# Ten ring buffers and five rounded copies in place of eleven and four, and rounding five chunks ahead

## The chip, the cores and the metric

One Trainium2 chip, eight NeuronCores of two dies. All eight cores run the same program on their own rows of data; nothing passes between them. The metric is the device time of the slowest core, in microseconds.

## What is computed

Two layers of a streaming encoder. Each layer is feed-forward, mixer, feed-forward, each between two RMS norms:

```python
def _swiglu(x, w_gate, w_up, w_down):
    return (jax.nn.silu(x @ w_gate) * (x @ w_up)) @ w_down

def _layer(h, ...):
    h = h + 0.5 * _rmsnorm(_swiglu(_rmsnorm(h, g[0]), f1g, f1u, f1d), g[1])
    m, ... = _mixer(_rmsnorm(h, g[2]), ...)   # w_in, pool / window attention / conv, gates, w_branch, w_out
    h = h + _rmsnorm(m, g[3])
    h = h + 0.5 * _rmsnorm(_swiglu(_rmsnorm(h, g[4]), f2g, f2u, f2d), g[5])
```

The model width is 1024, the feed-forward width 2816. Each core has 128 rows (frames), some of them and in layer 0 another 64 "halo" rows computed only so that its neighbours' data need not be fetched. Every core therefore reads all weights, 195 MB in float32.

## The kernel before

**Chunks.** The weights come as a stream of 186 chunks of 1 MB (128 partitions x 2048 float32), in the order of use. A feed-forward phase has 33 chunks (22 for gate and up, in blocks of four, the last block of two; 11 for the down projection), a mixer phase 27. The six phases start at chunks 0, 33, 60, 93, 126 and 153. In a feed-forward phase a block `j` has its last gate chunk at `gate_end` and its last up chunk at `up_end` (`block_chunks`).

**Three stages for every chunk.** SyncE (SP) loads it into one of `NR` buffers `raw` (L264). ScalarE (ACT) rounds it to fp32r into one of `NHI` buffers `w_hi` (`his`, L834). VectorE (DVE) subtracts: `w_lo = raw - w_hi` (`los`, L1115), written in place over `raw`. TensorE (PE) then multiplies, for four weight tiles of 128 rows each: x_hi and x_lo by w_hi (L400), x_hi by w_lo (L411), and in layer 0's first phases the halo rows by both (L420). When a chunk is through, `chunk_used` counts up.

**What releases what.** SP may load chunk c when chunk c-NR is used. ACT may round chunk c when it has landed and chunk c-NHI is used. DVE follows ACT's `hi_made`, PE follows `hi_made` and `lo_made`.

**How far ahead.** ACT and DVE run fixed programs, in which rounding and subtracting are put between the other work by `his(n + AHEAD)` and `los(n + AHEAD)`: "go on up to the chunk before n + AHEAD, then do what chunk n's result needs". In a block of a feed-forward phase:

```python
his(gate_end + AHEAD)              # ACT; then SiLU of the block (L961), and midt of the block before
los(gate_end + AHEAD)              # DVE; in the halo phase then sum_g (L1230), which silu_h (L968) needs
los(up_end + (AHEAD if halo else MID_LO))   # DVE; then mid (L1241), and in the halo phase mid_h (L1251)
his(c_end - 2 + AHEAD)             # ACT in y_stat, ahead of the seam's first square (L894)
los(c_end + SEAM_LO[PHASES[p]])    # DVE in add_y, ahead of y_gain (L1174)
```

**Seams.** Between two phases TensorE has nothing to multiply until the new h is there. The order of the work is: ACT squares the two halves of the result (L894, L901, with a table load between) and takes the root (L905); DVE makes y_gain (L1174), the reciprocal (L1177) and h (L1180); PE turns h (L458); ACT and DVE make x_hi and x_lo; PE begins the first chunk. Meanwhile PE does `WARM` matmuls that nobody reads (L429). In the first phase a block's mid and mid_h are turned by PE (L511, L518) after the second chunk of the following block; PE waits there for both.

Of the kernel before, what the change touches and what calls it, by code (L numbers as in the profile page):

```python
# [66 lines left out]
CHUNK_AT = np.concatenate([[0], np.cumsum([k * c * P for k, c in CHUNK_SHAPES])]).tolist()  # L67


NR, NHI = 11, 4  # L70


AHEAD, MID_LO = 4, 3
SEAM_LO = {"ffn": 2, "mix": 1}

WARM, FIRST_WARM = 10, (8, 9, 2, 3)
# [1489 lines left out]
```

## Time and profile before

| | |
|---|---|
| median of 3 runs (lowest, highest) | 674.65 us (673.11, 735.55) |
| the profiled execution, its own time | 669.98 us |
| its span on the slowest core (8 cores) | 667.8 us (666.1 to 667.8) |
| TensorE busy / VectorE busy / ScalarE busy | 98% / 82% / 72% of the span |
| weight queue's share of the 16 DMA engines | 87.5% |
| granted TensorE clock, mean by core | 0.997 to 0.999 |

The profile is of one execution, on core 3, the slowest. Times in it are microseconds from the first instruction of that core. The weight queue's share is over the whole span; stages differ.

### The profile page before, as it was taken

To read this page: it belongs to the slowest core of one execution; us is meant where nothing else is said; L and a number is where in the kernel's file an instruction comes from. 1 tells how busy PE (TensorE), PEld (TensorE's weight loads), DVE (VectorE), ACT (ScalarE), POOL (GpSimd) and SP (SyncE) were. 2 spreads that over 40 slices of the span, in tenths; PEclk is the share of its full clock that TensorE was granted. 3 is DMA by queue.
4 is the path that set the end of the run, shared out by engine and by line. 5 is a ranking of instruction groups with operands and counts; after the bars stand their busy time and mean duration, and the time that the engine had idled before them with its cause. 6 is when DMAs were issued, how large, how long until landed. Compare 5 with 4: busy or idle time off the path is not lost.

```text
span 667.8 us, 8530 instructions; the slowest of 8 cores (666.1 to 667.8 us)
## 1 busy us (share of the span) xinstructions
PE 656.3 (98%) x3397; PEld 538.2 (81%) x3397; DVE 546.6 (82%) x479; ACT 480.0 (72%) x504; POOL 61.6 (9%) x89
## 2 busy tenths in 40 slices
PE   8999999999999999999999999999999999999996
PEld 6788889888787887788888788888787877888885
DVE  3688676645879779999998799897799799999984
ACT  4976546444696597897777797776888677987772
POOL 1513200000170000100000100000520000000000
PEclk9999999999999999999999999999999999999999
DMA  8999998666379979999999999999999999999950
GB/s 240 328 337 329 324 331 284 217 211 231 127 217 332 339 242 274 349 291 337 342 344 341 337 325 342 348 339 347 326 339 339 346 339 322 341 344 346 346 189 31
DMA packets 30167, 200.58 MB, mean 300 GB/s; under 512 B 4480, under 2 KB 4640, under 8 KB 6432
## 3 DMA queue, kind: packets, MB, share of 16 engines
q1 hardware_dynamic: 28016, 196.46, 87.5%
q0 software_dynamic: 2112, 3.58, 1.8%
q8 instruction: 27, 0.44, 0.3%
q14 instruction: 12, 0.10, 0.1%
HBM read 198.71 MB, written 1.54 MB: 300 GB/s over the span
## 4 chain that ended last, share of the span: by engine, by line
PE 80%; DVE 8%; DMA 5%; ACT 3%; issue 2%; SPq 1%; DVEq 0%
PE ps L400 42%; PE ps L411 21%; PE ps L420 9%; DMA raw<-weights 5%; DVE w_lo L1115 4%; PE ps L511 1%; ACT w_hi L834 1%; PE ps L458 1%; PE ps L682 1%; DVE y_gain L1174 1%; PE ps L679 1%; PE ps L714 1%; ACT w_hi L929 1%; DVE mid_both L1379 0%; DVE silu_both L1381 0%
## 5 line engine op out<-in xcount | busy, mean ns | idle before, releaser
L1115 DVE TENSOR_TENSOR w_lo<-raw,w_hi 128x2048 fp32r<-128x2048 f32 x183 | 415.3, 2297 | 62.8 <-ACT w_hi L834 62.3
L834 ACT CAST w_hi<-raw 128x2048 fp32r<-128x2048 f32 x183 | 346.3, 1915 | 83.6 <-PE ps L411 40.8
L400 PE MATMUL ps<-w_hi,x_hi 128*128 128x512 f32 (+1 forms) x576 | 212.9, 383 | 0.6 <-ACT w_hi L929 0.5
L400 PE MATMUL ps<-w_hi,x_lo 128*128 128x512 f32 (+1 forms) x576 | 208.3, 375 | 0.0
L411 PE MATMUL ps<-w_lo,x_hi 128*128 128x512 f32 (+1 forms) x576 | 144.9, 376 | 0.2 <-DVE w_lo L1115 0.2
L400 PEld LDWEIGHTS ps<-w_hi,x_hi 128*128 128x128 f32 x576 | 108.0, 188 | 22.1 <-ACT w_hi L929 1.6
L400 PEld LDWEIGHTS ps<-w_hi,x_lo 128*128 128x128 f32 x576 | 108.5, 188 | 18.4
L411 PEld LDWEIGHTS ps<-w_lo,x_hi 128*128 128x128 f32 x576 | 102.8, 188 | 20.8 <-DVE w_lo L1115 1.4
L400 PE MATMUL ps<-w_hi,midt_hi 128*128 128x512 f32 x176 | 68.9, 392 | 0.0
L400 PE MATMUL ps<-w_hi,midt_lo_t 128*128 128x512 f32 x176 | 68.6, 390 | 0.0
L289 POOL PARTITION_BROADCAST g_row<-sc x12 | 14.0, 1166 | 399.7 <-DVE h L1180 290.6
L411 PE MATMUL ps<-w_lo,midt_hi 128*128 128x512 f32 x176 | 47.1, 390 | 0.0
L411 PEld LDWEIGHTS ps<-w_lo,midt_hi 128*128 128x128 f32 x176 | 33.0, 188 | 6.9
L400 PEld LDWEIGHTS ps<-w_hi,midt_hi 128*128 128x128 f32 x176 | 33.1, 188 | 6.8
L400 PEld LDWEIGHTS ps<-w_hi,midt_lo_t 128*128 128x128 f32 x176 | 33.1, 188 | 6.7
L420 PE MATMUL ps<-w_hi,x_halo 128*128 128x512 f32 (+1 forms) x112 | 28.1, 375 | 0.2 <-DVE x_halo L1151 0.2
L420 PE MATMUL ps<-w_lo,x_halo 128*128 128x512 f32 (+1 forms) x112 | 27.9, 374 | 0.0
L420 PEld LDWEIGHTS ps<-w_hi,x_halo 128*128 128x128 f32 x112 | 20.0, 188 | 4.4 <-DVE x_halo L1151 0.7
L420 PEld LDWEIGHTS ps<-w_lo,x_halo 128*128 128x128 f32 x112 | 20.1, 188 | 3.8
L961 ACT ACTIVATE silu_both<-ps,stat 128x512 f32<-128x512 f32 (+1 forms) x24 | 15.6, 652 | 9.7 <-PE ps L411 9.5
L855 ACT ACTIVATE x_hi<-ps,prm 128x128 fp32r<-128x128 f32 x48 | 13.1, 384 | 12.9 <-PE ps L458 12.9
L1241 DVE SCALAR_TENSOR_TENSOR mid_both<-ps,stat,silu_both 128x512 f32<-128x512 f32 (+1 forms) x24 | 16.9, 703 | 6.6 <-PE ps L411 5.6
(203 smaller groups left out, 542.8 us busy)
## 6 DMA issues: line engine op xcount, KB each, us to landing
raw<-weights SPq DMA_DIRECT2D x185, 1024.0 KB, 15.4
raw<-weights SPq DMA_DIRECT2D x4, 256.0 KB, 6.4
h<-x_main SPq DMA_DIRECT2D x1, 512.0 KB, 4.4
att<-k_ext POOLq DMA_DIRECT2D x4, 128.0 KB, 5.4
vx<-v_ext POOLq DMA_DIRECT2D x2, 256.0 KB, 10.1
o_kvp<-kvp POOLq DMA_DIRECT2D x2, 256.0 KB, 8.5
o_y<-h SPq DMA_DIRECT2D x2, 256.0 KB, 2.4
hh<-x_halo SPq DMA_DIRECT2D x1, 256.0 KB, 6.3
```

The source lines that it names most:

```text
L289: pool.partition_broadcast(g_row[:, n * BANK:(n + 1) * BANK], at).then_inc(g_spread, 1)
L400: pe.matmul(out, xs(part, k), column(hi, c, k, cols), start=first and part == 0, stop=False)
L411: mm = pe.matmul(out, xs(0, k), column(lo, c, k, cols), start=False, stop=last)
L420: mm = pe.matmul(out, xs(k), column(part, c, k, cols), start=first and is_hi, stop=last and not is_hi)
L458: t = pe.transpose(bank(b, P, k * P), tile_of(h, 2 * pair + k), ident[:, :])
L511: t = pe.transpose(bank(6, P, i * P), mid[j % 2][:, i * P:(i + 1) * P], ident[:, :])
L679: pe.matmul(ps[32 * j:32 * j + 32, 2 + t, S_EXT:S_EXT + P], qt[u][:, t * P + 32 * j:t * P + 32 * j + 32], kx[u][:, j * P:(j + 1) * P], sta ...
L834: act.copy(w_hi[c % NHI][:, 0:n], raw[c % NR][:, 0:n]).then_inc(hi_made, 1)
L855: x = act.mul(x_hi[:, k * P:(k + 1) * P], ps[:, b, i * P:(i + 1) * P], g_col(s, k))
L961: act.activation(silu_t[j % 2][:, 0:w], ps[:, 2 * (j % 2), 0:w], ACT.Silu, scale=st(X_IV + s)).then_inc(silu_done, 1)
L1115: dve.tensor_tensor(w_lo[c % NR][:, 0:n], raw[c % NR][:, 0:n], w_hi[c % NHI][:, 0:n].bitcast(F32), ALU.subtract).then_inc(lo_made, 1)
L1241: dve.scalar_tensor_tensor(mid[j % 2][:, 0:w], ps[:, 2 * (j % 2) + 1, 0:w], st(X_IV + s), silu_t[j % 2][:, 0:w], ALU.mult, ALU.mult).then_ ...
```

## The change

Four numbers change. There are ten `raw` buffers in place of eleven and five `w_hi` in place of four, which together take the same memory (each is 8 KB a partition). `AHEAD` goes from 4 to 5 and `MID_LO` from 3 to 4, so every `his` and `los` with one of them goes one chunk further than before. `SEAM_LO`, and the calls with a plain chunk number (such as `his(c0 + C_CX + 2)` at the halo's seam), stay. As AHEAD and NHI grow together, the cast that ends a `his(n + AHEAD)` still waits for the same `chunk_used >= n`.

```diff
-NR, NHI = 11, 4
-
-
-AHEAD, MID_LO = 4, 3
+NR, NHI = 10, 5
+
+
+AHEAD, MID_LO = 5, 4
 SEAM_LO = {"ffn": 2, "mix": 1}
```

## Rows read from the trace of the kernel before

**Rows 1.** The page: the chain that ended last, by engine

```profile
PE 80%; DVE 8%; DMA 5%; ACT 3%; issue 2%; SPq 1%; DVEq 0%
```

**Rows 2.** Waits, longest first: engine, line, releaser: us in total, times, longest

```profile
PEld ps L400 <- ACT w_hi L929: 1.6, 4, 0.9
...
PEld ps L411 <- DVE w_lo L1115: 1.4, 4, 0.6
```

**Rows 3.** The load queue's own waits (SP)

```profile
SPq L264 <- PE ps L411: 392.4, 138, 6.7
SPq L264 <- PE ps L420: 167.2, 37, 16.0
```

**Rows 4.** Busy time by stretch: us, five engines, PEclk, DMA share, GB/s

```profile
170.00:276.00 106.00, 104.91 (x651) 84.96 (x650) 90.74 (x98) 80.79 (x107) 16.68 (x21) 1.00 0.81 262
276.00:373.00 97.00, 96.79 (x462) 80.36 (x462) 90.11 (x66) 76.72 (x67) 2.61 (x4) 1.00 0.98 333
373.00:472.00 99.00, 99.00 (x472) 82.16 (x470) 87.28 (x64) 77.17 (x68) 2.57 (x4) 1.00 1.00 339
```

**Rows 5.** Timeline, ACT, start of the first phase: start, us, instruction [idle before]

```profile
26.23 1.92 ACT L834 CAST w_hi<-raw 128x2048 fp32r<-128x2048 f32 x1 [0.23 <-DMA raw<-weights]
...
31.22 0.72 ACT L968 ACTIVATE silu_h<-sum_g,stat 64x512 f32<-64x512 f32 x1 [0.24 <-DVE sum_g L1230]
31.85 3.70 ACT L834 CAST w_hi<-raw 128x2048 fp32r<-128x2048 f32 x2
...
36.35 1.91 ACT L834 CAST w_hi<-raw 128x2048 fp32r<-128x2048 f32 x1 [0.19 <-DMA raw<-weights]
```

**Rows 6.** Timeline, DVE, the same stretch

```profile
30.45 0.68 DVE L1230 TENSOR_TENSOR sum_g<-ps,low_g 64x512 f32<-64x512 f32 x1
33.77 4.49 DVE L1115 TENSOR_TENSOR w_lo<-raw,w_hi 128x2048 fp32r<-128x2048 f32 x2 [2.65 <-ACT w_hi L834]
...
39.56 0.74 DVE L1251 SCALAR_TENSOR_TENSOR mid_h<-sum_u,stat,silu_h 64x512 f32<-64x512 f32 x1
```

**Rows 7.** Timeline, PE, the same stretch: the turning of mid_h

```profile
40.84 0.46 PE L518 MATMUL ps<-ident,mid_h 64*128 64x64 f32 x4
```

**Rows 8.** Timeline, ACT, the seam at chunk 126 and after it

```profile
466.32 1.92 ACT L834 CAST w_hi<-raw 128x2048 fp32r<-128x2048 f32 x1 [1.18 <-DMA raw<-weights]
468.14 0.58 ACT L894 ACTIVATE square<-ps 128x512 f32<-128x512 f32 x1
...
470.94 0.30 ACT L905 ACTIVATE stat<-stat 128x1 f32<-128x1 f32 x1
...
494.89 1.90 ACT L834 CAST w_hi<-raw 128x2048 fp32r<-128x2048 f32 x1 [0.67 <-DMA raw<-weights]
```

**Rows 9.** Timeline, ACT, the seam at chunk 93: its first square

```profile
370.66 0.60 ACT L894 ACTIVATE square<-ps 128x512 f32<-128x512 f32 x1 [0.75 <-PE ps L411]
```

**Rows 10.** Timeline, DVE, the seam at chunk 126

```profile
471.86 0.16 DVE L1177 RECIPROCAL stat<-stat 128x1 f32<-128x1 f32 x1
```

**Rows 11.** Timeline, PE, the seam at chunk 126

```profile
469.78 2.43 PE L429 MATMUL ps<-x_hi 128*128 128x512 f32 x10
472.60 1.63 PE L458 MATMUL ps<-ident,h 128*128 128x128 f32 x8 [0.40 <-DVE h L1180]
```

**Rows 12.** Timeline, PE, the first and the last matmuls of the program

```profile
1.45 3.78 PE L429 MATMUL ps<-midt_hi 128*128 128x512 f32 x8 [1.45 <-DVE midt_hi L1397]
...
660.80 1.07 PE L411 MATMUL ps<-w_lo,midt_hi 128*128 128x512 f32 x4
```

**Rows 13.** Busy time by stretch, after the last matmul (columns as in rows 4)

```profile
664.00:668.00 4.00, 0.00 (x0) 0.00 (x0) 1.22 (x4) 0.00 (x0) 0.00 (x0) 0.59 0.35 131
```

**Rows 14.** Timeline, DVE, the seam at chunk 60, mixer to feed-forward

```profile
270.18 6.68 DVE L1115 TENSOR_TENSOR w_lo<-raw,w_hi 128x2048 fp32r<-128x2048 f32 x3
...
276.85 1.28 DVE L1174 TENSOR_TENSOR y_gain<-ps,g_row 128x512 f32<-128x512 f32 x2
```

**Rows 15.** Timeline, ACT, the same seam

```profile
276.96 0.19 ACT L901 ACTIVATION_READ_ACCUMULATOR square<-ps 128x1 f32 x1
```

## The prediction

> **What bounds the kernel now.** I read the page's chain first: TensorE is 80% of the work that ended last, the transfers 5% [rows 1]. The list of waits then says what TensorE waits for: on rounded weights 1.6 us and on low parts 1.4 us in the 667.8 us span, four times each [rows 2]. So at present TensorE is almost never short of a prepared chunk, and a fifth prepared copy has next to nothing to save there. The chip's other limit is the load stream. All 175 loads that need a slot waited for TensorE to free one (138 + 37) [rows 3]: the ring is always full of loads under way or landed. By stretch the transfer engines are 0.81 busy in the first mixer, up to 276 us, and 0.98 to 1.00 busy from there to 472 us [rows 4]. In that later stretch loads come one after another at the engines' own pace, 333 to 339 GB/s or 3.1 us for a chunk of 1.05 MB, and TensorE, which uses up 33 chunks in 97 us there (2.9 us each, its seam included), eats slowly into what has landed. The seams, where TensorE has only dummy matmuls, and the start are where a late engine shows, so I read their timelines, ACT first.
>
> **What the change does in a steady stretch.** AHEAD, MID_LO and NHI grow together, so ACT and DVE run the same program at the same moments with chunk c+1 where chunk c stood. That adds no instruction and moves none against TensorE: 0. What it costs is landing time, twice. A cast needs its chunk one chunk sooner. And with ten slots chunk n is issued when chunk n+1 was before, so in a busy stream it takes that chunk's place and lands when n+1 landed. The pace: chunk 127 was cast at 466.32, the moment it landed, chunk 136 at 494.89 likewise [rows 8] (casts are in chunk order, and the last before the seam's square is 126 + 1). That is 28.57/9 = 3.17 us a chunk. So a cast slot loses about 6.3 us of cover against landing. While the stream isn't saturated the cover is ample; I cost that at nothing, and where it is gone is the seam below.
>
> **The start.** Here the lead must be made in the open. Before the first low_g ACT casts chunks 3 and 4, in the new kernel 5 too. Chunk 4 landed by 26.23 and chunk 7 by 36.35, where ACT had waited for them [rows 5], 3.37 us a chunk, so chunk 5 lands at about 29.6. Cast 1.91, low part 2.29: from 31.5 DVE is busy until 33.8, and sum_g, which began at 30.45 [rows 6], begins there, 3.35 later. ACT's silu_h waits for it (31.22 becomes 34.6) and two casts follow silu_h: of 5 and 6 from 31.85 before, of 6 and 7 from 35.2 now. Their low parts ran from 33.77 for 4.49 to 38.26, and mid_h ended at 40.30, 2.04 after them. Now the low parts run from 37.1 to 41.6, and mid_h ends at 43.6. TensorE turned mid_h at 40.84 [rows 7]; it will wait until 43.6, about 2.7 us. Bounds: 1.7, if chunk 5 has already landed when cast 4 ends; 3.3, if nothing covers the delay. After it the next blocks have slack of over 2 us on mid_h (a turn comes two whole chunks after mid can begin), so I take **+2.7** once.
>
> **The seam at chunk 126.** This is the largest term. ACT's `his(c_end - 2 + AHEAD)` ahead of the square L894 now includes chunk 128. The old cast of 127 already waited for its landing and the square followed at 468.14 [rows 8]. New 128 lands where old 129 did, 466.32 + 2 x 3.17 = 472.7; cast 1.92, so the square starts at 474.6, 6.5 later. The square's chain to the root ended 3.1 us after its start and is unchanged: 477.7. The old reciprocal ran at 471.86 [rows 10], held a little by DVE's own low part; the new one comes some 0.4 after the root, at 478.1. So h, and with it the turn at 472.60 [rows 11], come **+6.2** later. Queued behind that cast on ACT are both squares and the root, behind these DVE's y_gain and h, and for h TensorE. Bounds from the pace: with 2.9 us a chunk 5.7, with 3.4 us 6.7. Before the seam the late casts hold SiLU and mid of the last full block too, by a us or so; TensorE is then closer to the seam's end and that wait is inside the 6.2. At the seam at 93 the third chunk is 95, landing where 96 did: by the same pace 31 chunks before 466.32, at 368.1, cast by 370.0, and the square there begins at 370.66 [rows 9]. It just fits, 0.
>
> **The clock after that wait.** The dummy matmuls at this seam end at 469.78 + 2.43 = 472.2 [rows 11]; with the wait TensorE stands idle for 6.6 us. In the old trace the last matmuls end at 661.9 [rows 12], and the mean granted clock of 664 to 668 us is 0.59 [rows 13], so most of that stretch is at the half level (1.2 GHz in place of 2.4): an idle stretch of this size has room for the fall. What work costs that begins at the half level is seen at the program's start: eight dummy matmuls took 3.78 us [rows 12] where ten took 2.43 [rows 11], of which eight would be 1.94, so 1.84 more. I add **+2.0**, that rounded up for the turns of h, which come first; bounds 0 (the clock may stand through a wait inside the program) and 2.5 (a slow burst a third longer). The Trainium skill (TensorE: Matmul & The Clock Gate, HAM oscillation) says that a long wait for a transfer between bursts of matmuls lets the clock fall, so that the next burst begins slow; a rule against this change. By it the sum below is +10.3, by granted clocks of this trace inside the span alone, all full, it would be +8.3. No run here shows it yet.
>
> **What is saved.** At the two mixer-to-feed-forward seams SEAM_LO stays, so of three low parts before y_gain (6.68 us, 270.18 to 276.86) one has been made earlier. y_gain's halves ran at 276.85 for 1.28 [rows 14]; the second needs only the second square, there at 277.15 [rows 15], and could end 0.3 sooner: **-0.6** for both, 0 at least. The halo's seam at 33 keeps its plain limits: nothing.
>
> **The sum.** 2.7 + 6.2 + 2.0 - 0.6 = +10.3 us. Made against the profiled execution: span 667.8 to 678.1, its own time 669.98 to 680.3. The median shown is 674.65, 4.7 above the profiled execution, so I predict 674.65 + 10.3 = **685.0 us**, 1.5% more. With all low bounds 1.7 + 5.7 + 0 - 0.6 = +6.8 (681.5), with all high ones 3.3 + 6.7 + 2.5 = +12.5 (687.2).
>
> **Rivals.**
> *The ring is deep enough.* The landing is hidden at the seam: if chunks 127 to 129 come at 2.7 us or the stream has caught up earlier, the cast of 128 ends before the square may begin. For it: before, ACT waited only 1.18 us there [rows 8]. Against: the share of 1.00 for 99 us [rows 4]. It would leave 2.7 - 0.6 = +2.1: 676.8.
> *Faster.* TensorE's waits on prepared weights go away with the longer lead. All of them are 3.0 us [rows 2], most at the start, where no lead exists yet; with 0.6 at the seams -3.6: 671. A gain of 2% has no row that could hold it.
> *Slower by over 2%: the stream itself is slower than in the profile.* The runs without a profile are 3.1 and 4.7 us longer than the profiled one. If that is the stream, every landing after about 290 us slips: from chunk 71 to 129 there are 58 chunks, so 3% more a chunk, 0.09 us, puts the seam at 126 5.4 us later, and the seam at 93, which now just fits, into the chain as well. That is +10.3 + 5.4 = +15.7: 690.4. It passes 2% (13.5 us) from 1.8% on, 3.2/58 = 0.055 us a chunk. Against it: engines already at 1.00 in the profile.
> *It does nothing.* The start's mid_h has cover that I don't see, and the landing fits: 674.65 within 1.
>
> **How the numbers follow.** Forecast 0.55; deep ring 0.15; slower stream 0.21; nothing 0.05; faster 0.04. The likeliest is 685.0, its own range 681.5 to 688. For eight in ten the range goes to the deep ring's 676.8 and most of the slower stream: 676 to 692. Over 2% is about what a measurement of this kernel can tell from no change: faster 0.02, within 0.76, slower 0.22.
>
> **What would show it.** In the new profile: TensorE's L518 at about 43.6 with some 2.7 us idle before; at the seam at 126 a cast ending just before L894, itself released by a load, and some 6 to 7 us of idle time ahead of L458; a granted clock under 1 right after; more waits of ACT's casts on loads, with hardly any more TensorE waits on w_hi or w_lo; three seams (33, 60, 93) as long as before or shorter. The forecast is wrong if the casts late in the third feed-forward phase don't wait for landings, or if waits of TensorE on w_lo appear inside a phase.

## The result and the profile after

| | before | changed |
|---|---|---|
| median of 4 runs each (lowest, highest) | 674.44 us (673.11, 735.55) | 683.0 us (681.17, 695.09) |
| the profiled execution, its own time | 669.98 us | 683.36 us |
| its span on the slowest core (8 cores) | 667.8 us (666.1 to 667.8) | 681.3 us (677.1 to 681.3) |
| granted TensorE clock, mean by core | 0.997 to 0.999 | 0.990 to 0.994 |

The ratio is 1.0113, 95% interval 1.0091 to 1.0136: the changed kernel is 6 to 9 us slower. The two profiled executions stand further apart, 13.4 us, because that of before was 4.5 us below its own median (on two other chips its median is 670 us); why is open. On some chips a stretch of an execution runs at a granted clock of 0.81, which makes it some 20 us longer; ratios are made without such executions where a kernel has others, and where it has none the text says so.

The profile after is that of core 6. The page's chain gives TensorE less and the transfers more than [rows 1]:

```profile
PE 75%; DMA 11%; DVE 6%; ACT 4%; issue 2%; SPq 1%; DVEq 0%; ACTq 0%
```

The list of waits of the changed kernel (engine, line, releaser: us in total, times, longest) and the line of before that answers to its first:

```profile
ACT w_hi L834 <- DMA raw<-weights: 44.9, 37, 3.2
...
PE ps L458 <- DVE h L1180: 6.0, 2, 5.1
...
PEld ps L400 <- ACT w_hi L922: 1.1, 2, 0.9
```

```profile
ACT w_hi L834 <- DMA raw<-weights: 13.8, 12, 2.6
```

ACT's casts wait for landings three times as often. TensorE's longest wait is for h, 5.1 us at the seam at 126; on prepared chunks it waits as little as in [rows 2].

**Where the time went.** chunk_used counts up when TensorE has finished a chunk, and the trace holds the moment on every core. The table has the time between such moments as a mean over the eight cores, before and after. "Wait at 126" runs from the end of chunk 125 to the first turn of h (L458), "chunk 126" from there to the end of that chunk. On core 6 chunk 125 ended at 477.11 and L458 began at 484.46, so 7.35.

| stretch | before | changed | difference | predicted |
|---|---|---|---|---|
| start: chunks 4 to 6 | 14.65 | 18.12 | +3.47 | +2.7 |
| seams at 60 and 153 together | 13.71 | 13.22 | -0.49 | -0.6 |
| seam at 93 | 6.61 | 7.16 | +0.55 | 0 |
| chunks 94 to 125 | 89.99 | 91.93 | +1.94 | inside the 6.2 |
| wait at 126 | 2.44 | 8.00 | +5.56 | +6.2 |
| chunk 126 | 4.40 | 5.87 | +1.47 | +2.0 |
| chunks 127 to 152, 34 to 59 | 178.24 | 177.83 | -0.41 | 0 |
| mean span of the cores | 666.89 | 678.94 | +12.05 | +10.3 |

**The start.** Timelines (start, us, instruction, idle before) of ACT, DVE and PE on core 6; they answer to [rows 5 to 7]:

```profile
29.71 1.92 ACT L834 CAST w_hi<-raw 128x2048 fp32r<-128x2048 f32 x1 [0.47 <-DMA raw<-weights]
```

```profile
33.87 0.68 DVE L1230 TENSOR_TENSOR sum_g<-ps,low_g 64x512 f32<-64x512 f32 x1
...
42.97 0.74 DVE L1251 SCALAR_TENSOR_TENSOR mid_h<-sum_u,stat,silu_h 64x512 f32<-64x512 f32 x1
```

```profile
34.60 1.20 PE L420 MATMUL ps<-w_hi,x_halo 128*128 128x512 f32 x4 [1.29 <-DVE sum_g L1230]
...
42.40 0.66 PE L511 MATMUL ps<-ident,mid_both 128*128 128x128 f32 x4 [1.16 <-DVE mid_both L1241]
43.77 0.46 PE L518 MATMUL ps<-ident,mid_h 64*128 64x64 f32 x4 [0.71 <-DVE mid_h L1251]
```

Chunk 5 is cast at its landing, sum_g begins after its low part at 33.87, mid_h ends at 43.71. TensorE waits there as foretold, but first for something the prediction left out: the halo matmuls L420 write over the bank that sum_g still has to read, and wait 1.29 us for it. On core 3 the clock fell as well. Busy time by stretch (columns as in [rows 4]; the clock is the third number from the end):

```profile
42.00:44.00 2.00, 1.56 (x8) 1.31 (x9) 2.00 (x2) 0.00 (x0) 0.00 (x0) 0.87 0.96 303
44.00:46.00 2.00, 2.00 (x6) 1.52 (x6) 0.65 (x2) 2.00 (x2) 0.00 (x0) 0.50 1.00 322
46.00:48.00 2.00, 2.00 (x9) 1.59 (x8) 2.00 (x1) 1.07 (x2) 0.00 (x0) 0.77 0.99 348
```

That core took 19.28 us for chunks 4 to 6; core 5 took 17.03. The wait for sum_g is there on five of the eight cores, those for mid_both and mid_h (about 1.2 and 0.7 us) on all.

**The seams at 93 and 126 and chunk 114.** ACT on core 6, to be held against [rows 8, 9]:

```profile
372.98 1.91 ACT L834 CAST w_hi<-raw 128x2048 fp32r<-128x2048 f32 x1 [0.82 <-DMA raw<-weights]
374.80 0.59 ACT L894 ACTIVATE square<-ps 128x512 f32<-128x512 f32 x1
...
478.38 1.91 ACT L834 CAST w_hi<-raw 128x2048 fp32r<-128x2048 f32 x1 [1.69 <-DMA raw<-weights]
480.19 0.58 ACT L894 ACTIVATE square<-ps 128x512 f32<-128x512 f32 x1
```

Both squares now stand right behind a cast that began when its chunk landed (95 and 128). TensorE, against [rows 11], and its turn of a mid in chunk 114:

```profile
441.87 0.66 PE L511 MATMUL ps<-ident,mid_both 128*128 128x128 f32 x4 [1.89 <-DVE mid_both L1241]
...
476.93 2.43 PE L429 MATMUL ps<-x_hi 128*128 128x512 f32 x10
484.46 1.97 PE L458 MATMUL ps<-ident,h 128*128 128x128 f32 x8 [5.10 <-DVE h L1180]
486.08 2.06 PE L400 MATMUL ps<-w_hi,x_hi 128*128 128x512 f32 x4
```

And the clock on core 6, by stretch:

```profile
443.00:445.00 2.00, 2.00 (x11) 2.00 (x11) 1.53 (x1) 1.66 (x1) 0.00 (x0) 0.50 1.05 356
...
482.00:487.00 5.00, 2.54 (x10) 2.20 (x11) 3.69 (x11) 3.06 (x13) 1.22 (x2) 0.67 0.98 342
487.00:489.00 2.00, 2.00 (x6) 1.53 (x5) 1.25 (x6) 1.74 (x6) 1.68 (x4) 0.50 0.93 324
...
491.00:493.00 2.00, 2.00 (x10) 1.65 (x9) 2.00 (x2) 2.00 (x2) 1.91 (x2) 1.00 0.88 288
```

After 5.1 us of idle time L458 takes 1.97 us where it took 1.63 [rows 11], and the first four matmuls of chunk 126 take 2.06 where ten dummies, at 1.00, took 2.43.

### The profile page after: what moved, and what is told of

Same layout as the page of the kernel before. It is cut to its first block, busy times and chain, and to the rows that moved or that the text cites. A ratio compares the mean times of both kernels' runs of the same rounds, so it can differ in the third digit from the quotient of the medians.

```text
span 681.3 us, 8529 instructions; the slowest of 8 cores (677.1 to 681.3 us)
## 1 busy us (share of the span) xinstructions
PE 659.6 (97%) x3397; PEld 542.2 (80%) x3397; DVE 548.7 (81%) x479; ACT 479.4 (70%) x504; POOL 69.6 (10%) x89
## 4 chain that ended last, share of the span: by engine, by line
PE 75%; DMA 11%; DVE 6%; ACT 4%; issue 2%; SPq 1%; DVEq 0%; ACTq 0%
PE ps L400 39%; PE ps L411 19%; DMA raw<-weights 11%; PE ps L420 8%; DVE w_lo L1115 2%; ACT w_hi L834 2%; PE ps L511 1%; PE ps L458 1%; PE ps L682 1%; PE ps L429 1%; PE ps L679 1%; PE ps L714 1%; DVE mid_both L1379 0%; DVE silu_both L1381 0%; DVE mid_both L1382 0%
## 5 line engine op out<-in xcount | busy, mean ns | idle before, releaser
L400 PEld LDWEIGHTS ps<-w_hi,x_hi 128*128 128x128 f32 x576 | 109.4, 191 | 20.7 <-ACT w_hi L922 1.1
L400 PEld LDWEIGHTS ps<-w_hi,x_lo 128*128 128x128 f32 x576 | 110.0, 191 | 18.8
L420 PE MATMUL ps<-w_hi,x_halo 128*128 128x512 f32 (+1 forms) x112 | 28.2, 376 | 1.5 <-DVE sum_g L1230 1.3
L420 PE MATMUL ps<-w_lo,x_halo 128*128 128x512 f32 (+1 forms) x112 | 27.9, 374 | 0.0
L420 PEld LDWEIGHTS ps<-w_hi,x_halo 128*128 128x128 f32 x112 | 19.9, 188 | 6.0 <-DVE sum_g L1230 1.7
L420 PEld LDWEIGHTS ps<-w_lo,x_halo 128*128 128x128 f32 x112 | 20.1, 188 | 3.8
L1213 DVE TENSOR_TENSOR midt_lo_t<-ps,midt_hi 128x512 fp32r<-128x512 f32 (+1 forms) x24 | 15.4, 641 | 7.6 <-ACT midt_hi L938 7.6
```

Source lines behind the costliest of these rows:

```text
L400: pe.matmul(out, xs(part, k), column(hi, c, k, cols), start=first and part == 0, stop=False)
L420: mm = pe.matmul(out, xs(k), column(part, c, k, cols), start=first and is_hi, stop=last and not is_hi)
L1213: dve.tensor_tensor(midt_lo_t[:, cols], ps[:, 6, 0:FFN_BLOCKS[j]], midt_hi[:, cols].bitcast(F32), ALU.subtract).then_inc(midt_lo_made, 1)
```

## Experiments

Two theories. **A, landings:** a cast waits for its chunk to land, because the ring of ten and the longer lead have used up about two landings of cover (the time between a chunk's landing and its cast). **B, order:** the casts and low parts that were moved ahead hold up urgent work on ACT and DVE, loaded or not. The clock has its own pair of theories, told in the expectations. All figures by stretch are means over the eight cores, as above.

| kernel | start | 94 to 125 | wait at 126 | chunk 126 | 127 to 152 | ratio to before (interval) |
|---|---|---|---|---|---|---|
| ring10_copies5 | 14.65 | 89.98 | 4.07 | 4.95 | 87.99 | 1.0049 (1.0028, 1.007) |
| lead4_start | 14.65 | 90.06 | 6.62 | 5.84 | 98.64 | medians 697.4 and 670.07 us |
| lead4_seam | 17.47 | 90.42 | 2.93 | 4.60 | 90.99 | 1.0147 (1.0125, 1.0168) |
| warm20 | 17.22 | 90.40 | 6.98 | 4.38 | 87.71 | 1.0116 (1.0097, 1.0135) |
| after_again | 17.30 | 90.19 | 7.47 | 5.75 | 98.83 | 1.0419 (1.0384, 1.0454) |
| start_warm | 14.65 | 90.21 | 7.38 | 4.37 | 87.70 | 1.0067 (1.005, 1.0084) |
| ring9_lead4 | 14.65 | 90.37 | 6.87 | 5.47 | 98.68 | 1.0385 (1.0364, 1.0407) |
| lead3b | 15.27 | 90.02 | 2.21 | 4.40 | 96.94 | 1.0291 (1.0271, 1.0311) |
| half_loads | 17.65 | 90.00 | 2.21 | 4.40 | 87.70 | 1.0024 (1.0003, 1.0045) |
| delay4 | 14.65 | 89.97 | 6.02 | 6.00 | 87.80 | 1.0062 (0.9983, 1.0142) |
| delay4_warm | 14.77 | 89.98 | 6.76 | 4.25 | 87.96 | 1.0047 (1.0027, 1.0066) |
| mid_lo3, cores 0 to 5 | 17.82 | 90.00 | 8.79 | 6.34 | 87.71 | 691.65 and 697.36; before 673.37 us |

The first four ran on a second chip, the next four on a third (before there: 670.07 and 669.93 us), the three after them on a fourth, the last on a fifth.

**ring10_copies5: the buffers without the lead.**

```diff
-AHEAD, MID_LO = 5, 4
+AHEAD, MID_LO = 4, 3
```

> Ten ring buffers and five rounded copies, but AHEAD and MID_LO stay at 4 and 3: the buffers of the change without its longer lead. Theory A (landings: each chunk lands one place later with ten buffers, and the lead asks for one chunk more, each worth 3.15 us at the seam at chunk 126): half of the seam's wait. From the end of chunk 125 to the first turn of h, 2.4 us before and 8.0 us in the changed kernel (means over the cores), takes about 5.0 us; no loss at the start (chunks 4 to 6 in 14.65 us as before, not 18.1); little clock loss at the seam; the whole +3 us, ratio 1.004. Theory B (the lead: earlier casts and low parts stand in ACT's and DVE's order ahead of urgent work, the ring's length doesn't matter): nothing at the seam, 2.4 us, ratio 1.000.

ACT at the seam, on its core 3:

```profile
469.19 1.92 ACT L834 CAST w_hi<-raw 128x2048 fp32r<-128x2048 f32 x1 [0.67 <-DMA raw<-weights]
471.01 0.58 ACT L894 ACTIVATE square<-ps 128x512 f32<-128x512 f32 x1
```

The order of before, with one buffer less, already makes the square stand behind a landing: 1.6 us more wait (4.07 against 2.44) and 0.55 in chunk 126. 0.0049 x 670 is 3.3 us, what A gave, and a little under half of the change's loss; B gave none. The wait itself was expected longer (5.0): on three cores chunk 127 landed early enough for 3.0 to 3.2.

**lead4_start and lead4_seam: the lead undone at one place.** `early` is 1 in the halo phase's first block, in four calls:

```diff
-his(gate_end + AHEAD)
+his(gate_end + AHEAD - early)     # likewise his(up_end ...), los(gate_end ...), los(up_end ...)
```

> The changed kernel, but block 0 of the first phase keeps a lead of 4 in its four calls (gate and up, his and los). Theory A and B: chunks 4 to 6 take 14.65 us again in place of 18.1, with no wait of TensorE for sum_g or mid_h; the third to sixth phases as in the changed kernel; 3.5 us less than that, ratio to before about 1.006. Rival (the start's wait only moves to block 1, whose low_g then waits for casts of chunks 8 and 9 that land at 40 to 46 us): the gain is eaten between chunks 6 and 14, ratio 1.010 or more.

The start is settled: 14.65 us on all cores, and TensorE's turns follow without a wait:

```profile
39.35 0.60 PE L511 MATMUL ps<-ident,mid_both 128*128 128x128 f32 x4
39.88 0.46 PE L518 MATMUL ps<-ident,mid_h 64*128 64x64 f32 x4
```

Nothing of it is given back up to chunk 32. Landing and order are not told apart there, as the edit undoes both, and the changed kernel's trace has both: on core 6 the casts of chunks 4 and 5 wait 2.14 and 0.47 us for landings, and the added cast itself takes 1.92. The whole time says nothing about the start: in the profiled execution the clock stood at 0.81 after the seam at 126, on all cores, until some 647 us, and in each of the other five at least four cores have a mean clock of about 0.95 or less.

```profile
480.00:640.00 160.00, 160.00 (x793) 133.12 (x793) 133.46 (x120) 115.45 (x124) 17.88 (x13) 0.81 0.90 300
```

The other place:

```diff
-his(c_end - 2 + AHEAD)
+his(c_end - 3 + AHEAD)
```

> The changed kernel, but the cast call ahead of the seams' squares goes one chunk less far (at the seam at 126 the square waits for the cast of chunk 127, no longer of 128). Theory A: the wait goes down by one landing, 3.1 us, so from the end of chunk 125 to the first turn of h 4.9 us in place of 8.0, and TensorE's idle time is short enough that less of the 1.5 us of half clock in chunk 126 is paid: 3.1 to 4.6 us less than the changed kernel, ratio to before 1.005 to 1.007. Theory B (it is the cast's own time that stands in the way): only 1.9 us less, 6.1 us, ratio 1.0085.

The wait at 126 goes down by 3.7 to 4.5 us (2.93, against 6.62 in lead4_start on the same chip and 7.47 on the third), more than a cast's own 1.9. But chunks 127 to 152 take 90.99 us in place of 87.7. ACT and PE of core 0 in that mixer:

```profile
505.44 1.92 ACT L834 CAST w_hi<-raw 128x2048 fp32r<-128x2048 f32 x1 [0.87 <-DMA raw<-weights]
...
508.99 0.37 ACT L1028 COPY d_t<-ps 128x256 f32<-128x256 f32 x1
```

```profile
509.42 0.65 PE L664 MATMUL ps<-d_t,wp 64*64 64x128 f32 x8 [2.37 <-ACT d_t L1028]
```

The stream is still behind; the lead now meets a landing at the next latency-bound step, d_t, and TensorE waits there. In each of the last three feed-forward phases it also costs 0.4 us, as block 0's mid comes later. So nothing was won: a miss of the total that speaks for A, since a wait for landings moves on until the stream has caught up.

**warm20: the clock at the seam.**

```diff
-keep_warm(WARM)
+keep_warm(WARM + (20 if s == 4 else 0))
```

> The changed kernel with 20 more dummy matmuls (4.6 us) at the seam at chunk 126 alone, while TensorE would wait for h. Clock theory (the clock falls because TensorE stands idle for 5 us, and the turns of h and chunk 126 then run at half clock): from the first turn of h to the end of chunk 126 4.4 us as before, not 5.9; granted clock 1.00 there; the wait itself unchanged at 8.0 us; 1.5 us less than the changed kernel, ratio about 1.009. Rival (chunk 126 is long because its low part comes late): still 5.9 us, ratio 1.011.

TensorE at the seam on its core 1:

```profile
473.77 6.96 PE L429 MATMUL ps<-x_hi 128*128 128x512 f32 x30
481.04 1.63 PE L458 MATMUL ps<-ident,h 128*128 128x128 f32 x8 [0.30 <-DVE h L1180]
```

L458 is back to 1.63 us and chunk 126 to 4.38: the 1.5 us were the clock. The ratio, 1.0116 in place of 1.009, doesn't show them; why is open, as the changed kernel without the dummies didn't run on that chip. The mean span of the cores, 673.06 us against 666.89 before on the first chip, does come to 1.009. On three cores TensorE has no idle time left before L458, so the dummies, and not h, set the wait there (6.62 to 6.68).

**after_again and start_warm.**

> The changed kernel once more, beside the kernel before on the chip that runs the others of this group. In the runs so far the granted clock, after TensorE's idle time at the seam at chunk 126, came back to 1.00 in the profile of the changed kernel, but stood at 0.81 from there to 640 us on all eight cores in the kernel with the shorter lead at the start. Theory C1 (that lower level belongs to the idle time itself, on some chips): 98 us for chunks 127 to 152 in place of 87.7, ratio about 1.04. Theory C2 (it belongs to that one kernel's timing): 87.7 us, from the end of chunk 125 to the first turn of h 7 to 8 us, chunks 4 to 6 in 17 to 18 us, ratio 1.011 to 1.014.

Theory C1 on this chip: on core 0 the clock goes from 1.00 to 0.81 at the seam.

```profile
280.00:470.00 190.00, 189.31 (x904) 157.29 (x903) 169.66 (x121) 144.91 (x123) 5.20 (x8) 1.00 0.99 338
...
480.00:640.00 160.00, 159.15 (x788) 132.42 (x789) 134.36 (x127) 114.74 (x129) 19.00 (x14) 0.80 0.91 297
```

By the cores' mean clocks (0.95 on at least four of eight) all six executions of the changed kernel were like this on the third chip, none of eleven of the kernel before; so there the change costs 4.2%, and not 1.1%.

> The changed kernel with both edits: a lead of 4 in the four calls of the first block, and 20 more dummy matmuls at the seam at 126. Theory A and the clock theory: the two add up. Chunks 4 to 6 14.65 us; the wait at the seam 6.3 to 7.0 us; from the turn of h to the end of chunk 126 4.4 us; granted clock 1.00 after it, also on a chip where the kernel with the lead of 4 alone stood at 0.81; 2.6 to 3.5 us less than with the dummy matmuls alone, ratio 1.007. Rival C2 (the lower clock comes from the start's timing, not from the idle time at the seam): 0.81 again after 480 us, ratio 1.04.

As expected, the ratio too, but for a wait of 7.38 in place of 6.3 to 7.0. What is left against before, 0.0067 x 670 or 4.5 us, is mostly that wait: 7.38 less the 2.44 of before.

**ring9_lead4: the same seam from the ring alone.** NR is 9, NHI 5, AHEAD 4, MID_LO 3.

> Nine ring buffers with the old lead (AHEAD 4, MID_LO 3; five rounded copies): the same two landings are lost at the seam as in the changed kernel, but both by the ring. Theory A: from the end of chunk 125 to the first turn of h 7 to 8 us, like the changed kernel's (7.0 to 8.0) and 3 us more than with ten buffers and this lead (4.1); TensorE idle for 5 us and a half clock after it; the start free of it, chunks 4 to 6 in 14.65 us; about +6.5 us, ratio 1.010. Theory B (the lead's place in ACT's and DVE's order is what costs): 2.4 to 4 us at the seam, ratio 1.005 at most.

ACT at the seam, on its core 5: the cast of chunk 127 began at its landing, and the square stands right behind it.

```profile
473.00 1.91 ACT L834 CAST w_hi<-raw 128x2048 fp32r<-128x2048 f32 x1 [1.48 <-DMA raw<-weights]
474.81 0.59 ACT L894 ACTIVATE square<-ps 128x512 f32<-128x512 f32 x1
```

6.87 us, within 0.6 of the changed kernel on this chip, at the old lead: theory B is out at this seam. The level of 0.81 came with it, so the ratio is 1.0385 in place of 1.010.

**half_loads: the suspected cause taken away.**

```diff
-sync.dma_start(raw[c % NR][:, 0:n], ...
+n_in = n // 2 if 96 <= c <= 129 else n
+sync.dma_start(raw[c % NR][:, 0:n_in], ...
```

> The changed kernel with its order, its ten buffers and its lead, but chunks 96 to 129 bring only the first half of their columns (half the bytes; ACT rounds that half twice, so that a cast's work stays, and DVE subtracts it once). It leaves out half of the weights of those 34 chunks. The stream is then far ahead of TensorE at the seam at 126. Theory A (it is the late landing that the seam's square waits for): from the end of chunk 125 to the first turn of h 2.2 to 2.4 us, in place of 7.5, with the same casts ahead of the square; chunk 126 in 4.4 us; granted clock 1.00 after it and 87.7 us for chunks 127 to 152; what stays is the start, 2 to 3.5 us, less 0.9 in the mixers and seams: ratio about 1.003. Theory B (the place of the casts in ACT's order costs, loaded or not): 6 us or more at the seam, the lower clock after it, ratio 1.03 or more.

On its core 1 the transfer engines are 0.64 busy in that stretch, and the last cast ahead of the square waited for TensorE to free a copy, not for a load; the square itself waits for TensorE:

```profile
373.00:472.00 99.00, 98.27 (x469) 81.67 (x468) 56.58 (x65) 81.84 (x102) 2.57 (x4) 1.00 0.64 206
```

```profile
468.32 1.05 ACT L836 CAST w_hi<-raw 128x1024 fp32r<-128x1024 f32 x1 [0.72 <-PE ps L412]
469.28 1.04 ACT L837 CAST w_hi<-raw 128x1024 fp32r<-128x1024 f32 x1
470.99 0.60 ACT L899 ACTIVATE square<-ps 128x512 f32<-128x512 f32 x1 [0.66 <-PE ps L412]
```

2.21 us at the seam, on all eight cores, with order, ring and lead of the change; the chunks 94 to 125 and 126 as before. DVE's subtractions are halved as well (56.58 us busy in place of 87.28 [rows 4]), so this run takes away a part of what B names as well; ring9_lead4 shows the wait without the new order. Together they settle A for the seam.

**lead3b: less lead on the old buffers.** NR 11, NHI 4, AHEAD 3, MID_LO 2, and `his(c_end + 2)` ahead of the square.

> Eleven buffers and four copies as before, with AHEAD 3 and MID_LO 2, the cast call ahead of the seams' squares kept where it was before (through chunk 127 at the seam at 126). Theory A: lead beyond what TensorE needs is worth nothing, so one chunk less of it changes nothing inside the phases: 90.0 us for each of chunks 61 to 92, 94 to 125 and 154 to 185, 2.4 us at the seam, ratio 0.998 to 1.002. Rival (the lead of 4 was just enough): TensorE waits on w_lo or mid inside the phases, 0.5 us or more in each block, ratio 1.01 or more.

Half right. The feed-forward phases don't miss the chunk of lead (90.0 each). The mixers do: 99.16 us for chunks 34 to 59 (90.20 before) and 96.94 for 127 to 152. TensorE waits there for low parts, on core 0:

```profile
PE ps L411 <- DVE w_lo L1115: 9.9, 6, 3.1
```

So a lead of 4 is what the mixers need; a fifth chunk of it saves them 0.4 us.

**delay4 and delay4_warm: the wait without late landings**, in the kernel before.

```diff
+for _ in range(4 if p == 3 else 0):
+    own(act.activation(square[:, :], h[:, :], ACT.Square))
```

> The kernel before, buffers and lead unchanged, with four extra squares of h (nobody reads them, 1.2 us each) on ACT just ahead of the first square of the seam at 126: the wait alone, with no late landing. Clock theory C1 (TensorE's idle time at this seam is what lowers the clock): 7.0 us from the end of chunk 125 to the first turn of h in place of 2.4; chunk 126 in 5.4 to 5.9 us from there; granted clock about 0.81 after it on all cores and 98 us for chunks 127 to 152; ratio 1.035 to 1.04, of which only 4.6 us are the wait. Rival C3 (the lower level needs the changed kernel's loads or buffers): clock 1.00 after chunk 126, 88 us, ratio 1.009.

> The same four extra squares in the kernel before, with 20 more dummy matmuls on TensorE at that seam. C1: the wait stays, 7.0 us, but chunk 126 takes 4.4 us, the granted clock stays at 1.00, chunks 127 to 152 take 88 us; ratio 1.007, the 4.6 us of the wait alone. Rival C3: no difference from the run without the dummy matmuls.

The wait came out shorter than meant, 6.02 us; with the dummies it is 6.76, set on six cores by the dummies themselves. The price of the half level is shown: 6.00 us for chunk 126, 4.25 with the dummy matmuls. The level of 0.81 is not: in the profile of delay4 the clock is back at 1.00 from 485 us, by stretch on core 6:

```profile
477.00:480.00 3.00, 3.00 (x10) 2.46 (x9) 2.17 (x9) 2.93 (x10) 2.59 (x5) 0.50 0.98 339
...
485.00:600.00 115.00, 113.73 (x677) 92.74 (x676) 105.35 (x100) 91.92 (x106) 8.03 (x7) 1.00 0.98 329
```

On this chip the kernel before, too, was some 16 us longer or more in 19 of 25 executions, so C1 and C3 can't be told apart here.

**mid_lo3: the stall in chunk 114.** MID_LO is 3, the rest as in the change.

> The changed kernel with MID_LO back at 3: a block's mid goes ahead of one low part more. Theory A: the small stall inside the third feed-forward phase (the turn of mid in chunk 114 waits because the low part of chunk 115, whose load is late, stands ahead of mid on DVE) goes away, 90.0 us for chunks 94 to 125 on every core in place of 90.0 to 90.9 (up to 94 where loads were slower); but the time isn't won, since the landing of chunk 128 sets the seam: from the end of chunk 125 to the turn of h it grows by the same, 7.5 to 8 us. Rival (the cast of 115 ahead of SiLU on ACT is what holds mid): 94 to 125 still up to 90.9.

On cores 0 to 5 the stall is gone, 90.0 us on each, though on one of them the stream ran at 3.18 us a chunk, and the wait at 126 is longer, 8.79 (7.5 to 8 were expected; the changed kernel itself didn't run on this chip). Cores 6 and 7 ran at 0.81 for a while in this execution, 280 to 376 us on core 6 among it:

```profile
280.00:376.00 96.00, 96.00 (x405) 80.99 (x405) 79.16 (x60) 69.30 (x62) 2.61 (x4) 0.81 0.96 308
```

These two waited only 2.21 us at 126: a TensorE that eats more slowly lets the stream catch up, and the change's loss at the seam is gone. That is A once more.

## Why the prediction was right, and where it was not

683.0 us lies 2 us from the forecast of 685.0, "within 2%" was the likeliest case, and for each large term an experiment takes the cause away and the time goes with it, though at the start landing and order went together. Step by step:

- *Steady stretches cost nothing:* right for chunks 7 to 32 and 61 to 92, 123.90 and 90.0 us before and after; chunks 94 to 125 lost 1.94 (below).
- *The start, +2.7:* mis-sized, +3.47. The step "It will wait until 43.6, about 2.7 us" counted one wait. There are up to three: L420 for sum_g (five cores), L511, L518, and on cores 2 and 3 a half clock behind them, up to 19.41 us for the three chunks.
- *The seam at 126, +6.2:* mechanism right (ring9_lead4, half_loads). The part "Before the seam the late casts hold SiLU and mid of the last full block too, by a us or so" was too small: 1.94 in the mean, about 4 on cores 6 and 7, where waits of 1.89 and 2.49 us brought the half clock with them. Wait and stall make 7.5. What is above 6.2 fits the stream's pace in this execution, 3.16 us a chunk from 73 to 129 against 3.13 before, over 56 chunks 1.5 us. mid_lo3, without the stall and with 8.79 us at the seam, speaks for the stall being only the earlier half of the same loss; it ran on another chip.
- *The clock, +2.0:* 1.47, and 5.1 to 6.2 us of idle time in place of 6.6. The Trainium skill (TensorE: Matmul & The Clock Gate, HAM oscillation) has the clock fall in a long wait for a transfer between bursts; the trace agrees, with 0.50 after the wait and 1.5 us saved by the dummy matmuls.
- *The seam at 93 "just fits, 0":* wrong by a little, +0.55: where the stream is slow, chunk 95 is late (1.0 us on core 2); 0.0 on the second and third chip, 0.2 and 0.8 in half_loads and mid_lo3 on the fourth and fifth.
- *Savings, -0.6:* -0.49 at the two seams; 0.41 more in the mixers, which I had put at nothing.
- *The sum against the profiled execution:* +12.05 for +10.3. That the median moved less than the profile, 8.6 us, was luck for the forecast.
- *Rivals:* the deep ring fell with the first profile, "faster" too. "Slower by over 2%" was tied to the stream alone. On the third chip the kernel did end over 2%, by a cause that stood in none of the rivals: the level of 0.81.

None of the kernels tried beats the one before; the best form of the change, start_warm, is 0.5 to 0.8% slower.

## What to carry to other kernels

Where loads are the saturated resource, a buffer moved from the load ring to a prepared copy costs up to one landing (here 1.6 us for the eleventh, 2.8 more for the tenth), and a chunk of lead about as much (2.6 us more in lead4_start than in ring10_copies5); the price appears not in the steady loop but at the first step that is bound by latency and stands behind a prepared chunk. Undoing the lead there alone only moves the wait to the next such step. A stall of TensorE has a second price, the clock (1.5 us here); dummy matmuls until the data comes took it away.

## What was not expected of the hardware

The clock fell after waits much shorter than the 6.6 us that I had costed: 1.89 us on core 6 at chunk 114, 1.16 and 0.72 us in a row on core 3 at the start; but core 6, with the same two waits at the start, kept 1.00.

The level of 0.81, between TensorE's two, began in the profiles of lead4_start, after_again and ring9_lead4 between 483 and 491 us on all eight cores and stayed until 646 to 652 us, with matmuls running on at 1.00 behind it. It cost 11 us in chunks 127 to 152 and 8 in 154 to 185, more than the wait. On the second and third chip it came, by profile and by the cores' mean clocks, in every execution of these three kernels, which have the full idle time at the seam, on four to eight cores, and in six of nine of ring10_copies5. Of 45 executions there of the kernel before, lead4_seam, warm20, start_warm and lead3b, which have less idle time or none, three had a low mean clock (0.85 to 0.94 on four cores). On the first chip the changed kernel's profile doesn't have it (one of its four executions has a mean clock of 0.96 on two cores); on the fourth the kernel before often ran so, and some executions of delay4_warm did. The idle time is thus a likely trigger, and not the only one; what decides it is open. The Trainium skill (TensorE: Matmul & The Clock Gate, Part 1: The HAM clock gate) tells of a current limit that takes a whole die to 13/16 of the clock, 0.81, once three of its cores run dense matmuls, and holds it while they do. The level agrees; but here eight cores ran dense matmuls at a mean clock of 0.997 to 0.999 through the whole kernel before, in the others the clock came back to 1.00 under the same load, and in mid_lo3 two cores of a die had it while the other two stood at 1.00.
